# Beta of each head pair turned over by VectorE in blocks of 32, no longer by products on TensorE

## The chip, the cores and the metric

The kernel runs on the eight cores of one Trainium2 chip. The cores don't talk to each other: each one computes its own 32 rows of the prompt and its own sample sequence, with the same program. The metric is the time on the device of the slowest core, in microseconds (us); lower is better. All arithmetic is in 32 bit floats.

## The reference, cut to what matters

One step of a hybrid decoder layer: an input projection, three branches (RWKV-7 time mixing, a gating unit, cross attention to a memory), their gated sum, and a gated MLP with a small convolution. The change lies in the time mixing alone:

```python
kk = kk / jnp.maximum(jnp.sqrt(jnp.sum(kk * kk, axis=-1, keepdims=True)), 1e-12)
a_vec = -kk
b_vec = kk * a_h            # "beta"

def step(S, inp):
    r_t, w_t, k_t, v_t, av_t, bv_t = inp
    sa = jnp.einsum('bhvk,bhk->bhv', S, av_t)
    S = S * w_t[:, :, None, :] + sa[..., None] * bv_t[:, :, None, :] + v_t[..., None] * k_t[:, :, None, :]
    return S, jnp.einsum('bhvk,bhk->bhv', S, r_t)
```

There are 16 heads of 64 channels. The state S of a head is carried over the prompt's 256 rows, and for the sample over 8 rows.

## The kernel before, in words

**The recurrence in chunks.** The scan over rows is replaced by small products. The columns of a frame are cut into 5 chunks of 64: four for the prompt's rows, and a fifth (columns 256 to 319) whose first ten columns hold two empty ones and the sample's eight, with nothing behind them. Two heads lie on the 128 partitions at a time, so there are 8 head pairs, called pair 0 to pair 7 (`j` in the code). For a pair TensorE makes some 27 small steps, most of them ten products of 64x64 (two heads times five chunks): A and B multiply alpha with beta, A2, B2, B4, RT1, RT2, Q, QT, Q2, QT2, QT4 invert the triangular part by repeated squaring, Z0 to Z3 apply the inverse to the pair's columns `zc`, and G, S0, S1, S2, S3, X, y bring the states and the result. Each step writes one of three PSUM banks of a ring (`RING_BANKS`), or bank 7 for the steps of the tail (S1, S2, S3, X, y, mean, var), and is then "taken" out of the bank by VectorE (`chain_take`, `tail_take`) or by ScalarE; `TAKEN_BY` says by whom. TensorE waits for a take before it needs its result and before it uses the bank again. In bank 7 each use waits for the take of the use before (`turn_free`).

**Beta's transpose.** The columns `zc` of a pair hold, per chunk, beta with rows and channels swapped (`ZB` says where), beside columns for the own rows (from step Cb). In the kernel before the swap is a ring step of its own, beT: ten products of beta with an identity (`m_id`) behind A and B, taken by ScalarE with two copies into `zc`. The step Z0 reads `zc` first, and its take writes over it.

**Other transposes.** Three further tiles, alT, vT and kaT, are turned by VectorE already: the event `turn_tile` issues four 32x32-block transposes for each of two heads. `TURN_AFTER` says behind which segment of a pair, and the semaphore `turned` counts them.

**The order.** `plan()` writes one list of events, and every engine walks through it in that order, each doing its own part. A pair is ten segments (`SEGMENTS`); here they are called segment 1 to 10. A segment issues its ring steps, then a tail step of the pair before, then one part of the preparation of the next pair (`PREPARE_AFTER`), then the turned tiles, then extra work (norms of the memory, `mem_add`, `mem_scale`), and last a share of the stream of large weight products (`feed_for`), in proportion to the segment's weight. The large products keep TensorE busy while the small steps' results are taken. Segment 4 has no ring step of its own pair, but the next pair's z, za and ssq. ScalarE's queue holds in segment 5 the exponentials of the next pair (event `logs`, which wait for VectorE's logarithms), and only behind them, in segment 6, the takes of Q and QT.

**The weights.** SyncE's queue streams the weights in units of 1 MB through eight buffers, and more buffers join as the first phase sets memory free; several of these wait for `heads_done`, the last result of pair 7.

**The engines' own waits.** VectorE and ScalarE wait after each instruction for its completion (`Chain.do`).

Of the kernel before, what the change touches and what calls it, by code (L numbers as in the profile page):

```python
# [45 lines left out]
CH = 64  # L46
NC = 5
T = NC * CH
# [37 lines left out]
TAKEN_BY = {"A": "d", "B": "d", "beT": "a", "A2": "a", "B2": "a", "Bk": "d", "RT1": "d", "B4": "a", "Cb": "d", "z": "a", "za": "a",  # L86
# [3 lines left out]
SEGMENTS = [(("A", "B", "beT"), "S1", 3), (("A2", "B2", "Bk"), "S2", 2), (("RT1", "B4", "Cb"), "S3", 2), ((), None, 1),  # L90
# [7 lines left out]
TURN_AFTER = [[], [("alT", 0), ("alT", 1)], [], [], [], [("vT", 0), ("vT", 1)], [("kaT", 0), ("kaT", 1)], [], [], []]  # L98
# [310 lines left out]
def hybrid_step(nc, A, O):  # L409
    ctx = ExitStack()  # L410
    with ctx:
# [267 lines left out]
        def _(pe):  # L679
# [23 lines left out]
            def heads(out, pairs):  # L703

                for m, (a, b) in enumerate(pairs):
                    for h in range(2):
                        r = slice(64 * h, 64 * h + 64)
                        ins = pe.matmul(out[r, :], a[r, :], b[r, :], start=m == 0, stop=m == len(pairs) - 1)  # L708
                return ins
# [10 lines left out]
            def chain_step(name, j):  # L720
# [16 lines left out]
                def turned(a):  # L737
                    for c in range(NC):
                        ins = heads(c_(o, c), [(c_(a, c), const("m_id"))])
                    return ins  # L740

# [15 lines left out]
                def state(c, n, before=None, at=0):  # L757
# [15 lines left out]
                if name in ("XB", "S0", "G"):  # L773

                    pe.wait_ge(S("turned"), 2 * (3 * j + {"G": 1, "XB": 2, "S0": 3}[name]))
# [5 lines left out]
                elif name == "beT":  # L781
                    ins = turned(be[p])
# [303 lines left out]
        def _(act):  # L1086
# [23 lines left out]
            for e in EVENTS:  # L1110
# [57 lines left out]
                elif kind == "ring":  # L1168
# [6 lines left out]
                    zc = zcs[j % 2]  # L1175
                    if name == "beT":
                        ring_done(act, name, j)
                        copy(zc[:, 0:ZB[3] + CH], ring_bank(name, j)[:, 0:4 * CH])
                        copy(zc[:, ZB[4]:ZB[4] + CH], ring_bank(name, j)[:, 4 * CH:T], "taken_act")
                    elif name == "z":  # L1180
# [115 lines left out]
        def _(dve):  # L1296
# [91 lines left out]
            vv.do(dve.memset(stat, 0.0))  # L1388
            dve.wait_ge(S("params_in"), 16)
# [3 lines left out]
            for e in EVENTS:  # L1393
# [86 lines left out]
                elif kind == "turn_tile":  # L1480
                    _, name, h, j = e
                    src, dst = {"vT": (vx[j % 2], v_t), "kaT": (ka[j % 2], ka_t), "alT": (alp[j % 2][:, CH:T], al_t[:, 0:T - CH])}[name]
# [302 lines left out]
```

## Time and profile before

| | us |
|---|---|
| median of 3 runs | 1099.77 (1098.69 to 1101.8) |
| profiled execution | 1097.19 |
| span of its slowest core (core 3) | 1095.4 |
| spans of the eight cores | 1086.0 to 1095.4 |
| TensorE, VectorE, ScalarE busy on that core | 907.1, 374.2, 191.9 |

The span is the time from the first to the last instruction of a core; the profiled execution is 1.8 us longer than the span of its slowest core and 2.6 us shorter than the median. In the rows below, PE is TensorE (PEld its weight loads), DVE is VectorE, ACT is ScalarE, SPq is SyncE's DMA queue. A 32 bit product shows as two instructions, so ten products are a row with "x20". A value in square brackets at the end of a row is the idle time of the engine just before the row's first instruction, and what ended it.

### The profile page before, as it was taken

The page shows a single profiled execution, that of the slowest core. Times are in us where ns is not written, and L with a number is a line of the kernel's source. Part 1 is how long each engine was busy: PE and PEld are TensorE (multiplying, and loading weights), DVE is VectorE, ACT ScalarE, POOL GpSimd, SP SyncE. Part 2 cuts the span into 40 slices and gives each one's busy share as a digit, 9 for nine tenths or more (in the row PEclk, how much of TensorE's full clock was granted, in tenths as well). Part 3 has the DMA queues.
Part 4 walks back from the last instruction along what each step waited for, and adds up shares of the span by engine and source line. Part 5 has one row for each costly group of instructions (what it writes and reads, how often), then busy time and mean ns, then how long its engine had stood idle before and what let it go on. Part 6 is the DMA issues. An engine that isn't in the chain of part 4 may idle for free.

```text
span 1095.4 us, 17129 instructions; the slowest of 8 cores (1086.0 to 1095.4 us)
## 1 busy us (share of the span) xinstructions
PE 907.1 (83%) x7220; PEld 450.4 (41%) x7220; DVE 374.2 (34%) x914; ACT 191.9 (18%) x392; POOL 37.7 (3%) x76
## 2 busy tenths in 40 slices
PE   5998999899999999997999974876976766666665
PEld 2653654465657474754655421221621111111111
DVE  5264632435655474776632101011101110111012
ACT  3121312214141323232312001210000000000001
POOL 0000010000000000000000100000000000000010
PEclk9999999899999999998999998799999999999999
DMA  8969996339596979785869999999999999999996
GB/s 267 323 206 333 340 265 244 118 128 328 190 318 248 293 258 300 248 274 196 268 195 334 315 346 346 343 325 345 347 325 346 345 332 343 345 327 346 341 333 230
DMA packets 48428, 319.17 MB, mean 291 GB/s; under 512 B 6640, under 2 KB 8976, under 8 KB 11104
## 3 DMA queue, kind: packets, MB, share of 16 engines
q1 hardware_dynamic: 44448, 305.90, 82.8%
q0 software_dynamic: 3904, 12.17, 3.6%
q8 instruction: 58, 0.95, 0.4%
q14 instruction: 18, 0.15, 0.1%
HBM read 316.68 MB, written 1.37 MB: 290 GB/s over the span
## 4 chain that ended last, share of the span: by engine, by line
PE 54%; DMA 40%; DVE 3%; issue 1%; ACT 1%; SPq 0%; DVEq 0%; ACTq 0%
PE bank L692 19%; DMA weight_ring<-in_w_up 15%; PE bank L708 10%; DMA weight_ring<-in_w_down 10%; PE bank L893 8%; PE bank L899 5%; DMA rows_and_state<-in_w_out 3%; DMA ends_and_queries<-in_w_down 3%; DMA small<-in_w_up 3%; DMA small<-in_w_down 3%; DMA weight_ring<-in_w_frame 3%; PE bank L877 3%; PE bank L700 1%; PE bank L1009 1%; PE bank L987 1%; PE bank L965 1%
## 5 line engine op out<-in xcount | busy, mean ns | idle before, releaser
L692 PE MATMUL bank<-weight_ring,x_and_work 128*64 128x512 f32 x1312 | 313.0, 608 | 76.1 <-DMA weight_ring<-in_w_up 33.9
L692 PEld LDWEIGHTS bank<-weight_ring,x_and_work 128*64 128x64 f32 x1312 | 85.4, 138 | 268.4 <-issue 156.0
L893 PE MATMUL bank<-x_and_work,weight_ring 128*128 128x266 f32 x288 | 103.7, 445 | 17.0 <-DMA weight_ring<-in_w_frame 12.7
L1304 DVE TENSOR_SCALAR x_and_work<-x_and_work,consts 128x16 f32<-128x16 f32 x11 | 2.6, 236 | 326.1 <-ACT x_and_work L1093 326.1
L1090 ACT ACTIVATE x_and_work<-bank 128x256 f32<-128x256 f32 (+3 forms) x96 | 42.4, 442 | 360.5 <-PE bank L708 150.9
L708 PEld LDWEIGHTS bank<-x_and_work 64*64 64x64 f32 x2240 | 74.8, 136 | 33.5 <-issue 30.2
L708 PE MATMUL bank<-x_and_work 64*64 64x64 f32 x2240 | 85.9, 222 | 0.0
L899 PE MATMUL bank<-x_and_work,weight_ring 128*128 128x266 f32 x256 | 79.3, 392 | 0.0
L893 PEld LDWEIGHTS bank<-x_and_work,weight_ring 128*128 128x128 f32 x288 | 54.8, 207 | 33.1 <-issue 22.4
L1486 DVE STREAM_TRANSPOSE x_and_work<-x_and_work 32x160 f32<-32x160 f32 (+1 forms) x192 | 62.4, 325 | 6.6
L1300 DVE TENSOR_TENSOR x_and_work<-x_and_work 128x320 f32<-128x320 f32 (+3 forms) x98 | 51.8, 529 | 10.8 <-ACT x_and_work L1284 7.8
L899 PEld LDWEIGHTS bank<-x_and_work,weight_ring 128*128 128x128 f32 x256 | 49.6, 194 | 9.3
L708 PE MATMUL bank<-consts,x_and_work 64*64 64x64 f32 (+4 forms) x896 | 39.4, 227 | 0.0
L1093 ACT ACTIVATE x_and_work<-bank 128x512 f32<-128x512 f32 (+1 forms) x23 | 12.9, 560 | 143.1 <-PE bank L700 143.0
L1300 DVE TENSOR_TENSOR x_and_work<-bank,consts 128x320 f32<-128x320 f32 (+1 forms) x32 | 15.2, 475 | 65.9 <-PE bank L708 65.4
L667 POOL DMA_DIRECT2D out_conv_rows<-x_and_work x44 | 21.8, 502 | 427.8 <-ACT x_and_work L1090 427.6
L708 PEld LDWEIGHTS bank<-consts,x_and_work 64*64 64x64 f32 x896 | 32.4, 137 | 7.6 <-issue 7.6
L692 PE MATMUL bank<-consts,x_and_work 128*64 128x512 f32 x88 | 23.0, 643 | 11.8 <-DMA consts<-in_w_up 4.8
L877 PE MATMUL bank<-weight_ring,x_and_work 128*128 128x512 f32 x64 | 31.7, 618 | 0.0
L1300 DVE TENSOR_TENSOR x_and_work<-x_and_work,params 128x496 f32<-128x496 f32 x44 | 29.7, 675 | 1.5
L692 PE MATMUL bank<-rows_and_state,x_and_work 128*64 128x512 f32 x88 | 21.2, 603 | 10.7 <-DMA rows_and_state<-in_w_up 6.9
L692 PE MATMUL bank<-ends_and_queries,x_and_work 128*64 128x512 f32 x88 | 21.2, 602 | 9.9 <-DMA ends_and_queries<-in_w_down 6.7
(276 smaller groups left out, 829.3 us busy)
## 6 DMA issues: line engine op xcount, KB each, us to landing
weight_ring<-in_w_own SPq DMA_DIRECT2D x80, 1024.0 KB, 12.3
weight_ring<-in_w_up SPq DMA_DIRECT2D x49, 1024.0 KB, 33.6
weight_ring<-in_w_down SPq DMA_DIRECT2D x27, 1024.0 KB, 33.8
weight_ring<-in_w_branch SPq DMA_DIRECT2D x21, 1024.0 KB, 12.2
weight_ring<-in_w_frame SPq DMA_DIRECT2D x18, 1024.0 KB, 12.9
weight_ring<-in_w_query SPq DMA_DIRECT2D x8, 1024.0 KB, 8.3
weight_ring<-in_w_out SPq DMA_DIRECT2D x8, 1024.0 KB, 29.2
w_ranks<-in_w_up SPq DMA_DIRECT2D x7, 1024.0 KB, 34.3
```

The costliest lines, as they stand in the source:

```text
L667: pool.dma_start(O["conv_rows"][n, :, g, m, :], u_tok[m % 3][64 * g + s - 1:64 * g + s + 1, :])\
L692: ins = pe.matmul(out[64 * h:64 * h + 64, :], x, w[:, 512 * h:512 * h + 512], start=start, stop=stop)
L700: ins = pe.transpose(out[:, 128 * b:128 * b + 128], src[:, 128 * b:128 * b + 128], ident)
L708: ins = pe.matmul(out[r, :], a[r, :], b[r, :], start=m == 0, stop=m == len(pairs) - 1)
L877: ins = pe.matmul(bank[2 + h][:, :], x_t[:, k, A0:OFF], w[:, 512 * h:512 * h + 512], start=k == 0, stop=k == KD - 1)
L893: pe.matmul(b[0][:, 0:NF], w[:, 0:128], x_t[:, k, 0:NF], start=k == 0, stop=k == KD - 1)
L899: ins = pe.matmul(b[1][:, 0:NF], w[:, 128:256], x_t[:, k, 0:NF], start=k == 0, stop=k == KD - 1)
L965: pe.matmul(bank[r][:, 0:MEM], qk_t[:, k, r, :], mem_t[:, k, :], start=k == 0, stop=k == KD - 1)
L1090: aa.do(act.activation(dst, src, ACT.Copy, **kw), sem)
L1093: aa.turn(act.activation(dst, src, ACT.Copy, **kw), e)
L1300: vv.do(dve.tensor_tensor(o, a, b, op), sem)
L1486: vv.do(dve.transpose(c64(dst)[o, :, 32 * a:32 * a + 32], c64(src)[i, :, 32 * b:32 * b + 32]), "turned" if a and b else None)
```

## The change

Ring step beT goes: its ten products on TensorE and its two copies on ScalarE. In its place `turn_tile` turns beta on VectorE, behind segment 4 (`TURN_AFTER[3]`): for each head four transposes of a 32-row strip over the first four chunks (32x128), and, as the fifth chunk's columns lie elsewhere in `zc` and only its first 32 rows can be other than zero, two transposes of one 32x32 block. That is 12 instructions for a pair. The rows of the fifth chunk that are never written are zeroed once at the start. Z0 now waits for `turned` in place of ScalarE's copies, and the counts of the others that wait for `turned` are moved up by one tile for each pair.

```diff
-TAKEN_BY = {"A": "d", "B": "d", "beT": "a", "A2": "a", ...
+TAKEN_BY = {"A": "d", "B": "d", "A2": "a", ...
-SEGMENTS = [(("A", "B", "beT"), "S1", 3), (("A2", "B2", "Bk"), "S2", 2), ...
+SEGMENTS = [(("A", "B"), "S1", 3), (("A2", "B2", "Bk"), "S2", 2), ...
-TURN_AFTER = [[], [("alT", 0), ("alT", 1)], [], [], [], ...
+TURN_AFTER = [[], [("alT", 0), ("alT", 1)], [], [("beT", 0), ("beT", 1)], [], ...
-                def turned(a):
-                    for c in range(NC):
-                        ins = heads(c_(o, c), [(c_(a, c), const("m_id"))])
-                    return ins
...
-                         "Q": ["RT2", "B"], "QT": ["RT2"], "Z0": ["RT2", "beT", "Cb"], ...
+                         "Q": ["RT2", "B"], "QT": ["RT2"], "Z0": ["RT2", "Cb"], ...
-                if name in ("XB", "S0", "G"):
-                    pe.wait_ge(S("turned"), 2 * (3 * j + {"G": 1, "XB": 2, "S0": 3}[name]))
+                if name in ("Z0", "XB", "S0", "G"):
+                    pe.wait_ge(S("turned"), 2 * (4 * j + {"G": 1, "Z0": 2, "XB": 3, "S0": 4}[name]))
...
-                    if name == "beT":
-                        ring_done(act, name, j)
-                        copy(zc[:, 0:ZB[3] + CH], ring_bank(name, j)[:, 0:4 * CH])
-                        copy(zc[:, ZB[4]:ZB[4] + CH], ring_bank(name, j)[:, 4 * CH:T], "taken_act")
...
+            for p in range(2):
+                vv.do(dve.memset(zcs[p][:, ZB[4]:ZB[4] + CH], 0.0))
...
+                    src, dst = {..., "beT": (be[j % 2][:, 0:4 * CH], zc[:, 0:4 * CH])}[name]
+                    if name == "beT":
+                        for a in range(2):
+                            i, o = slice(64 * h + 32 * a, 64 * h + 32 * a + 32), slice(64 * h, 64 * h + 32)
+                            at = ZB[4] + 32 * a
+                            vv.do(dve.transpose(zc[o, at:at + 32], be[j % 2][i, 4 * CH:4 * CH + 32]))
```

TensorE at the start of pair 6, before. The first row is A and B, the second is beT, the six below are the step S1 of pair 5 in its two parts, and the last is the norm of the memory, which uses bank 7 next:

```order
L708 MATMUL bank<-x_and_work 64x64 x20
L708 MATMUL bank<-consts,x_and_work 64x64 x10
L708 MATMUL bank<-x_and_work,consts 64x64 x2
L708 MATMUL bank<-x_and_work 64x64 x2
L708 MATMUL bank<-rows_and_state,small 64x64 x2
L708 MATMUL bank<-x_and_work,consts 64x64 x2
L708 MATMUL bank<-x_and_work 64x64 x2
L708 MATMUL bank<-small 64x64 x2
L937 MATMUL bank<-rows_and_state,ones 128x256 x2
```

The same place now:

```order
L708 MATMUL bank<-x_and_work 64x64 x20
L708 MATMUL bank<-x_and_work,consts 64x64 x2
L708 MATMUL bank<-x_and_work 64x64 x2
L708 MATMUL bank<-rows_and_state,small 64x64 x2
L708 MATMUL bank<-x_and_work,consts 64x64 x2
L708 MATMUL bank<-x_and_work 64x64 x2
L708 MATMUL bank<-small 64x64 x2
L930 MATMUL bank<-rows_and_state,ones 128x256 x2
```

The ten products are gone, and S1 and what follows it stand directly behind B.

VectorE in segments 4 and 5 of pair 6, before: the take of ssq, one `mem_scale`, the takes of RT2, Ck and X, and the first of the next pair's logarithms:

```order
L1304 TENSOR_SCALAR x_and_work<-bank 128x266
L1309 SCALAR_TENSOR_TENSOR mem_region<-mem_region,params,small 128x256
L1300 TENSOR_TENSOR x_and_work<-x_and_work,bank 128x320
L1300 TENSOR_TENSOR small<-bank,consts 128x64
L1341 TENSOR_TENSOR x_and_work<-x_and_work,bank 128x128
L1309 SCALAR_TENSOR_TENSOR x_and_work<-x_and_work,consts 128x320
```

The same place now:

```order
L1292 TENSOR_SCALAR x_and_work<-bank 128x266
L1479 STREAM_TRANSPOSE consts<-x_and_work 32x32 x2
L1483 STREAM_TRANSPOSE consts<-x_and_work 32x4x32 x4
L1479 STREAM_TRANSPOSE consts<-x_and_work 32x32 x2
L1483 STREAM_TRANSPOSE consts<-x_and_work 32x4x32 x4
L1297 SCALAR_TENSOR_TENSOR mem_region<-mem_region,params,small 128x256
L1288 TENSOR_TENSOR x_and_work<-x_and_work,bank 128x320
L1288 TENSOR_TENSOR small<-bank,consts 128x64
L1329 TENSOR_TENSOR x_and_work<-x_and_work,bank 128x128
L1297 SCALAR_TENSOR_TENSOR x_and_work<-x_and_work,consts 128x320
```

Twelve transposes stand ahead of the takes of RT2, Ck and X and of the logarithms; in the other pairs they stand at the same place, in pair 7 between two pairs of `mem_scale`.

## Rows read from the trace of the kernel before

**Rows 1.** The page's busy tenths in 40 slices of 27.4 us each.
```profile
PE   5998999899999999997999974876976766666665
DMA  8969996339596979785869999999999999999996
```
**Rows 2.** Weight queue at pair 7's end: start, length, instruction; then its wait.
```profile
563.88 0.33 SPq L601 DMA_DIRECT2D small<-in_w_mem_v  x1
...
SPq L601 <- DVE heads_t L1300: 21.4, 1, 21.4
```
**Rows 3.** Waits of TensorE, 120 to 560 us: total, times, longest.
```profile
PE bank L918 <- DVE small L1339: 1.4, 1, 1.4
PE bank L937 <- DVE small L1339: 1.0, 1, 1.0
```
**Rows 4.** Weight loads of TensorE at pair 5: beT's x20, then S1.
```profile
408.41 0.67 PEld L708 LDWEIGHTS bank<-consts,x_and_work 64*64 64x64 f32 x20
409.00 0.20 PEld L708 LDWEIGHTS bank<-x_and_work,consts 64*64 64x64 f32 x4
```
**Rows 5.** TensorE in pair 0, just behind its beT.
```profile
99.89 1.94 PE L692 MATMUL bank<-weight_ring,x_and_work 128*64 128x512 f32 x8 [1.16 <-DMA weight_ring<-in_w_own]
```
**Rows 6.** Transposes on VectorE: alT of pair 4, then vT of pair 3.
```profile
365.71 2.67 DVE L1486 STREAM_TRANSPOSE x_and_work<-x_and_work 32x128 f32<-32x128 f32 x8
...
325.12 2.93 DVE L1486 STREAM_TRANSPOSE x_and_work<-x_and_work 32x160 f32<-32x160 f32 x8
```
**Rows 7.** Pair 0, segments 5 to 7: VectorE, ScalarE, TensorE.
```profile
115.92 0.49 DVE L1300 TENSOR_TENSOR x_and_work<-x_and_work,bank 128x320 f32<-128x320 f32 x1 [2.17 <-PE bank L708]
...
121.57 0.80 ACT L1090 ACTIVATE x_and_work<-bank 128x256 f32<-128x256 f32 x2
...
124.90 1.15 PE L708 MATMUL bank<-x_and_work 64*64 64x64 f32 x32
```
**Rows 8.** Pair 4, segments 5 to 7: VectorE, ScalarE, TensorE.
```profile
378.17 0.49 DVE L1300 TENSOR_TENSOR x_and_work<-x_and_work,bank 128x320 f32<-128x320 f32 x1 [1.44 <-PE bank L708]
...
381.33 1.28 ACT L1196 ACT_TABLE_LOAD   x1 [2.11 <-DVE x_and_work L1300]
...
384.82 0.80 ACT L1090 ACTIVATE x_and_work<-bank 128x256 f32<-128x256 f32 x2
...
387.84 0.86 PE L708 MATMUL bank<-x_and_work 64*64 64x64 f32 x22
```
**Rows 9.** Pair 6, segments 5 to 8, on VectorE, TensorE and ScalarE.
```profile
483.32 0.49 DVE L1300 TENSOR_TENSOR x_and_work<-x_and_work,bank 128x320 f32<-128x320 f32 x1 [1.65 <-PE bank L708]
...
487.83 0.56 DVE L1374 COPY consts<-bank 128x384 f32<-128x384 f32 x1 [0.55 <-PE bank L708]
...
490.22 1.04 PEld L708 LDWEIGHTS bank<-x_and_work 64*64 64x64 f32 x32 [0.85 <-ACT x_and_work L1090]
...
500.46 1.28 ACT L1192 ACT_TABLE_LOAD   x1 [4.59 <-DVE small L1348]
...
502.69 1.12 PE L700 MATMUL bank<-consts,scratch 128*128 128x128 f32 x4 [5.55 <-ACT scratch L1090]
```
**Rows 10.** Pair 7, segments 3 to 6, on VectorE and TensorE.
```profile
528.09 2.05 DVE L1309 SCALAR_TENSOR_TENSOR mem_region<-mem_region,params,small 128x256 f32<-128x256 f32 x4
530.17 0.49 DVE L1300 TENSOR_TENSOR x_and_work<-x_and_work,bank 128x320 f32<-128x320 f32 x1
530.95 0.29 DVE L1341 TENSOR_TENSOR x_and_work<-x_and_work,bank 128x128 f32<-128x128 f32 x1
...
533.44 0.66 PE L700 MATMUL bank<-consts,scratch 128*128 128x128 f32 x4 [0.76 <-ACT scratch L1090]
```
**Rows 11.** TensorE behind short waits, late phase; last, a stretch with its clock.
```profile
851.65 5.44 PE L692 MATMUL bank<-weight_ring,x_and_work 128*64 128x512 f32 x16 [1.97 <-DMA weight_ring<-in_w_down]
...
850.00:855.00 5.00, 3.35 (x10) 0.81 (x12) 0.00 (x0) 0.00 (x0) 0.00 (x0) 0.78 0.98 344
```
**Rows 12.** The same 16 instructions in pair 4, for comparison.
```profile
365.03 3.65 PE L692 MATMUL bank<-weight_ring,x_and_work 128*64 128x512 f32 x16
```

More of the change, by code:

```diff
@@ L83 @@
 N_PRM = _at
-TAKEN_BY = {"A": "d", "B": "d", "beT": "a", "A2": "a", "B2": "a", "Bk": "d", "RT1": "d", "B4": "a", "Cb": "d", "z": "a", "za": "a",
+TAKEN_BY = {"A": "d", "B": "d", "A2": "a", "B2": "a", "Bk": "d", "RT1": "d", "B4": "a", "Cb": "d", "z": "a", "za": "a",
             "ssq": "d", "RT2": "d", "gate": "a", "Ck": "d", "Q": "a", "QT": "a", "Z0": "d", "Q2": "a", "QT2": "a", "Z1": "d",
             "QT4": "a", "Z2": "d", "bonus": "d", "Z3": "d", "XB": "a", "G": "d", "S0": "d"}
-SEGMENTS = [(("A", "B", "beT"), "S1", 3), (("A2", "B2", "Bk"), "S2", 2), (("RT1", "B4", "Cb"), "S3", 2), ((), None, 1),
+SEGMENTS = [(("A", "B"), "S1", 3), (("A2", "B2", "Bk"), "S2", 2), (("RT1", "B4", "Cb"), "S3", 2), ((), None, 1),
             (("RT2", "gate", "Ck"), "X", 2), (("Q", "QT", "Z0"), "y", 2), (("Q2", "QT2", "Z1"), "mean", 2),
@@ L96 @@
                  ["rest"]]
-TURN_AFTER = [[], [("alT", 0), ("alT", 1)], [], [], [], [("vT", 0), ("vT", 1)], [("kaT", 0), ("kaT", 1)], [], [], []]
+TURN_AFTER = [[], [("alT", 0), ("alT", 1)], [], [("beT", 0), ("beT", 1)], [], [("vT", 0), ("vT", 1)], [("kaT", 0), ("kaT", 1)], [], [], []]
 RING_BANKS = (4, 5, 6)
@@ L780, in chain_step @@
                     ins = each(be[p], alp[p])
-                elif name == "beT":
-                    ins = turned(be[p])
                 elif name == "Cb":
@@ L1174, in _ @@
                         continue
-                    zc = zcs[j % 2]
-                    if name == "beT":
-                        ring_done(act, name, j)
-                        copy(zc[:, 0:ZB[3] + CH], ring_bank(name, j)[:, 0:4 * CH])
-                        copy(zc[:, ZB[4]:ZB[4] + CH], ring_bank(name, j)[:, 4 * CH:T], "taken_act")
-                    elif name == "z":
+                    if name == "z":
                         ring_done(act, name, j)
@@ L1481, in _ @@
                     _, name, h, j = e
-                    src, dst = {"vT": (vx[j % 2], v_t), "kaT": (ka[j % 2], ka_t), "alT": (alp[j % 2][:, CH:T], al_t[:, 0:T - CH])}[name]
+                    zc = zcs[j % 2]
+                    src, dst = {"vT": (vx[j % 2], v_t), "kaT": (ka[j % 2], ka_t), "alT": (alp[j % 2][:, CH:T], al_t[:, 0:T - CH]),
+                                "beT": (be[j % 2][:, 0:4 * CH], zc[:, 0:4 * CH])}[name]
+                    if name == "beT":
[3 more added lines that the diff above has]
+                            vv.do(dve.transpose(zc[o, at:at + 32], be[j % 2][i, 4 * CH:4 * CH + 32]))
                     for a in range(2):
```

2 rows, old and new, of the table needs are left out of this document.

## The prediction

> **What bounds the kernel now.** I read the page's slices first, to see where which engine is full. TensorE is at nine tenths or more in most slices of the first 600 us, and the DMA engines are at nine from there to the end [rows 1]. So two phases: first TensorE works through eight head pairs with large products between the small steps, and then 530 us of weights stream in. I then looked for what ties the two together. Late in the first phase the weight queue waits 21.4 us for `heads_t`, the last result of pair 7, and goes on at 563.88 us [rows 2]. From there the stream is never empty. The end is thus the time of pair 7's last result plus a stream that the change doesn't touch: what the pairs gain or lose up to 563.9 us passes to the end in full. In the first phase only waits of TensorE, and work in its own queue, count.
>
> The list of TensorE's waits from 120 to 560 us names few causes. One is VectorE's take of step S1, which is line 1339 [rows 3]: the use of bank 7 that follows S1 waits for it. Such a wait stands in three pairs, 1.0 us in pair 2 and the two shown in pairs 3 and 6. Others are the two long ones of pairs 6 and 7, which I read in the timeline around them [rows 9, 10].
>
> **What goes from TensorE.** beT's ten products start at 408.41 us, the next step's at 409.00 [rows 4]: 0.59 us a pair, 4.7 us for eight. What of it arrives depends on what comes next in the pair.
> - Pairs 2, 3 and 6: behind S1 stands a use of bank 7 that waits for VectorE already, by 1.0, 1.4 and 1.0 us [rows 3]. VectorE there works without a break from its take of A on, and A isn't moved. TensorE comes 0.59 us sooner and waits 0.59 us longer. Gain 0.
> - Pair 0: behind beT TensorE waits 1.16 us for a weight unit [rows 5], in a stretch where the DMA engines are full [rows 1]. The unit doesn't come sooner. Gain 0.
> - Pairs 1, 4, 5 and 7: large products follow, without a wait. Gain 4 x 0.59 = 2.36 us.
>
> ScalarE loses two copies a pair, at a place where VectorE's takes, not ScalarE's, are the late ones: 0. The two memsets lie in the first microseconds, ahead of the weights' arrival: 0. With a step less in the ring, a step behind beT's place waits for another bank's take, but always for one further back than its own operands need: 0. No DMA moves on SyncE's or GpSimd's queue.
>
> **What comes onto VectorE.** Eight transposes of 32x128 take 2.67 us, eight of 32x160 take 2.93 us [rows 6]. So one of 32x128 costs 0.334 us, and 32 columns of it 0.26 / 8 = 0.033 us. The 32x32 ones don't occur before. By that slope one costs 0.334 - 3 x 0.033 = 0.24 us; the bounds are 0.08 (a quarter of 0.334, if time went by columns alone) and 0.334 (no cheaper than four blocks). With 0.24 the block of twelve costs 8 x 0.334 + 4 x 0.24 = 3.63 us, and 3.0 to 4.0 between the bounds. I count 3.65 us, with the gap behind the last. That is more than six times what TensorE spent. The Trainium skill ("VectorE: DVE Perf Modes", Rules for kernel authors) calls VectorE's transpose the fastest for 32x32 blocks. By that rule the swap would be worth making for itself; these rows show it fast only for one block, not for the twelve instructions that a pair needs.
>
> Where it stands matters more. The twelve stand ahead of the takes of RT2, Ck and X and ahead of the next pair's logarithms. VectorE's idle time before RT2's take absorbs a part, and the rest is a delay of all that follows in its queue until it next idles.
> - Pairs 0 to 3: pair 0, the tightest of them, has 2.17 us of such idle time, so 1.5 us of delay. ScalarE's exponentials, which wait for the logarithms, and behind them its takes of Q and QT come that much later: they end at 122.37 us, now 123.9, and step Q2, which needs them, starts at 124.90 [rows 7]. Loss 0.
> - Pairs 4 and 5: 1.44 us of idle time, so a delay of 3.65 - 1.44 = 2.21 us. ScalarE had already waited 2.11 us for the logarithms, so it is delayed in full. Its takes of Q and QT end at 384.82 + 0.80 = 385.62 us, now 387.83, and Q2 starts at 387.84 [rows 8]. The margin is used up. I count 0.1 us in each for the signal between engines, 0.2 in all (0 to 1.0 by the block's bounds).
> - Pair 6: 1.65 us idle, a delay of 2.0 us. Here Q2 waits for ScalarE already, 0.85 us, so TensorE stands 2.0 us longer at 490.2. Part of it is absorbed: TensorE stands 5.55 us at 502.69 anyway, for a copy that is behind ScalarE's root, which waits for VectorE. VectorE has one more idle moment, 0.55 us before Z0's take, and none from there to the root [rows 9]. So the wait at 502.69 ends 2.0 - 0.55 = 1.45 us later. Loss 1.45.
> - Pair 7: VectorE has no idle time before RT2's take. The take of X ends at 530.95 + 0.29 = 531.24 us, now 534.9. The turn of a query tile at 533.44 uses bank 7 after X and so waits for that take [rows 10]. Loss 534.9 + 0.1 - 533.44 = 1.55 us. Q behind it needs RT2's take, which is done by then.
>
> Behind pair 7's Z0 VectorE idles again and TensorE alone goes on to the end.
>
> **The sum.** -2.36 + 0.2 + 1.45 + 1.55 = +0.85 us; with the block at 3.0 us pairs 4 and 5 lose nothing and 6 and 7 0.65 less each, -0.7; with 4.0 all four lose 0.35 to 0.4 more, +2.3. The profiled execution took 1097.19 us, so the changed one should take about 1098.0. The median stood 2.6 us above it: 1099.77 + 0.85, about 1100.6 us. A measurement of this kernel tells apart about 0.3%, 3.3 us, so this is no change.
>
> **Rival 1: the new waits don't appear, and only the gain is left.** The margin in pairs 4 to 7 could be larger than the timeline shows, or the block cheaper, say 2 us, if small transposes hide their fixed part. Then it is -2.4 us, 1097.4; with all eight gains 1095.1. For it speaks that in pairs 0 to 5 VectorE does stand idle in front of RT2's take. Against it: VectorE waits for each instruction's completion, the transposes shown don't overlap, and pair 7 has no idle time there. For more than 0.3% nearly all eight gains must arrive, which the waits at L1339 exclude. Chance 0.17, of it 0.05 for more than 3.3 us.
>
> **Rival 2, the slower side: the clock.** In the late phase TensorE stood 1.97 us, and the 16 instructions behind took 5.44 us, at a granted clock of 0.78 over that stretch [rows 11], where the same 16 take 3.65 us in pair 4 [rows 12]: 1.8 us lost, and it was running at the lower of its two levels, 1.2 GHz, for a while. The change makes new standstills of about 2.0 us in pair 6 and 0.76 + 1.55 = 2.3 us in pair 7, on TensorE's path. The mechanism decides if a standstill of two microseconds suffices there: each drop then costs 1.8 us or more, up to some 3 us in a place where TensorE is denser, so +0.85 + 2 x 1.8 = +4.5 to +6.9, 1104.2 to 1106.6. Against it: waits of 1.0 to 1.4 us in pairs 2, 3 and 6 left no mark. The Trainium skill ("TensorE: Matmul & The Clock Gate", Part 1) says that the clock is gated by how busy the array has been of late. By that rule the drop can come on one core and not on the next, and the slowest counts. Chance 0.18. One drop alone gives +2.7, within 0.3%; that is in the forecast's upper half.
>
> **Rival 3: the weight stream hides all.** If another transfer and not pair 7's last result set the stream's start, nothing would move: 1099.8. The 21.4 us wait speaks against it. Chance 0.1.
>
> **How the numbers follow.** Forecast 0.55 (from -0.7 to +2.7), rival 1 0.17, rival 2 0.18, rival 3 0.1. Range 1096.5 to 1105: from most of rival 1 to the lower half of rival 2, with the spread of the runs before (3.1 us) inside. Faster by over 0.3%: 0.05, from rival 1 with nearly all gains. Slower: rival 2 less the part under 3.3 us, and a little of the forecast with an unlucky median, 0.17. The rest, 0.78, is no change.
>
> **What would show it.** In the changed profile: VectorE about 29 us busier, with twelve transposes a pair of some 3.65 us; 80 products of TensorE fewer; the waits for S1's take 0.6 us longer in pairs 2, 3 and 6; RT2's take without idle time in front, in all pairs; Q2 just waiting in pairs 4 and 5; a wait of TensorE for ScalarE of 2 to 3 us at Q2 of pair 6; a wait of about 2.3 us at the query turn of pair 7; the first weight load behind pair 7 at 564.7 in place of 563.9 us. I am wrong if that load starts more than 2 us away from there, or if it doesn't and the end moves all the same.

## The result, and the profile after

| | before | changed |
|---|---|---|
| median, us | 1100.41 (1098.69 to 1102.55) | 1104.89 (lowest 1101.94) |
| ratio, 95% interval | | 1.0034 (1.0023 to 1.0044) |
| measured a second time | | 1.0028 (1.0013 to 1.0043) |
| profiled execution, span of core 3 | 1097.19, 1095.4 | 1103.03, 1101.2 |

The change costs 0.34%, about 3.7 us, and 3.1 us in the second measurement. The forecast was +0.85 us. In some executions cores of one die show a lower clock and take longer, and the ratios leave these out; of the profiles only that of pairs_0to6 has it, on cores 6 and 7, without which the median of its last stretch is the same. The page of the changed kernel, busy us, share of the span and instructions on core 3:

```profile
PE 905.4 (82%) x7060; PEld 448.1 (41%) x7060; DVE 400.4 (36%) x1012; ACT 187.0 (17%) x376; POOL 37.8 (3%) x76
```

VectorE is 26.2 us busier than the 374.2 us of before. What one transpose costs stands in the groups of VectorE's instructions (count, busy us, mean ns, idle before):

```profile
L1483 DVE STREAM_TRANSPOSE consts<-x_and_work 32x128 f32<-32x128 f32 x64 | 19.4, 303 | 2.2
L1479 DVE STREAM_TRANSPOSE consts<-x_and_work 32x32 f32<-32x32 f32 x32 | 6.5, 203 | 1.1
```

Together 25.9 us in eight pairs. The block of pair 6 in VectorE's timeline (start, length, instruction), and what stands behind it:

```profile
477.28 0.43 DVE L1479 STREAM_TRANSPOSE consts<-x_and_work 32x32 f32<-32x32 f32 x2
477.75 1.30 DVE L1483 STREAM_TRANSPOSE consts<-x_and_work 32x128 f32<-32x128 f32 x4
479.09 0.45 DVE L1479 STREAM_TRANSPOSE consts<-x_and_work 32x32 f32<-32x32 f32 x2
479.57 1.32 DVE L1483 STREAM_TRANSPOSE consts<-x_and_work 32x128 f32<-32x128 f32 x4
480.93 0.48 DVE L1297 SCALAR_TENSOR_TENSOR mem_region<-mem_region,params,small 128x256 f32<-128x256 f32 x1
481.45 0.49 DVE L1288 TENSOR_TENSOR x_and_work<-x_and_work,bank 128x320 f32<-128x320 f32 x1
```

From 477.28 to 480.93 it is 3.65 us, as counted. RT2's take behind it (481.45) has no idle time ahead, where it had 1.65 us [rows 9].

**Where the time went, stretch by stretch.** As a clock for each pair I take a product that every pair has: the first one of z of the next pair (L854, now L847), which TensorE makes in segment 4. Stretch n runs from z of pair n (in segment 4 of pair n-1) to z of pair n+1, and so holds beT of pair n. The last stretch runs from z of pair 7, in segment 4 of pair 6, to the first product of the step `scores` behind pair 7 (L974, now L967). These are its two ends on core 4 of the changed kernel, in TensorE's timeline:

```profile
475.19 0.72 PE L847 MATMUL bank<-scratch,w_ranks 64*128 64x266 f32 x4
...
561.81 1.09 PE L967 MATMUL bank<-x_and_work,ends_and_queries 128*64 128x256 f32 x8
```

That is 86.62 us. Worked out so for all eight cores, the median in us:

| stretch | 1 | 2 | 3 | 4 | 5 | 6 | last |
|---|---|---|---|---|---|---|---|
| before | 63.47 | 80.75 | 55.83 | 61.15 | 54.09 | 51.07 | 82.91 |
| changed | 62.93 | 80.73 | 55.47 | 60.57 | 53.56 | 51.14 | 86.64 |

Pairs 1, 4 and 5 gain 0.54, 0.58 and 0.53 us, pairs 2 and 6 nothing. (Stretch 3 is 55.83 us on every core of before, and 55.48 on every core of the changed kernel. It is 55.48 also in pair_7_only and in the two runs with idle transposes, which leave pair 3 as before, so its 0.36 us isn't the change's. In other runs single cores have 57.17; the last section says where.) The last stretch loses 3.7 us. In this trace all the loss up to the end of the pairs stands there. The waits for S1's take that eat the gain of pairs 2 and 6 are in the list of TensorE's waits from 120 to 560 us on core 3 (total, times, longest), against 1.4 and 1.0 us [rows 3] and 1.0 in pair 2, the last of these:

```profile
PE bank L911 <- DVE small L1327: 1.6, 1, 1.6
PE bank L930 <- DVE small L1327: 1.6, 1, 1.6
PE bank L700 <- DVE small L1327: 1.6, 1, 1.6
```

Two waits of TensorE in the changed kernel open it up, both from its timeline, first pair 6 on core 3:

```profile
488.28 1.15 PE L708 MATMUL bank<-x_and_work 64*64 64x64 f32 x32 [1.83 <-ACT x_and_work L1083]
...
500.12 1.11 PE L700 MATMUL bank<-consts,scratch 128*128 128x128 f32 x4 [4.95 <-ACT scratch L1083]
```

then pair 7 on core 4, the query tile's turn and the next use of bank 7 by such a turn:

```profile
531.35 0.63 PE L700 MATMUL bank<-consts,scratch 128*128 128x128 f32 x4 [2.35 <-DVE x_and_work L1329]
...
540.18 0.63 PE L700 MATMUL bank<-consts,scratch 128*128 128x128 f32 x4 [0.37 <-DVE small L1333]
```

Counted from the stretch's start, pair 6's query turn is at 24.8 us on all cores of the changed kernel and at 23.4 on all of before: +1.4. The turn of pair 7 comes 6.5 us behind the turn before it, where it was 4.9: +1.6. And the next turn follows 8.8 us behind that, where the same two were 7.3 us apart, as on core 4 of before:

```profile
528.43 0.66 PE L700 MATMUL bank<-consts,scratch 128*128 128x128 f32 x4 [0.76 <-ACT scratch L1090]
...
535.72 0.63 PE L700 MATMUL bank<-consts,scratch 128*128 128x128 f32 x4 [0.37 <-DVE small L1345]
```

This third piece, +1.5 us, was not in my sum. The windows of core 4 of the changed kernel show what it is (stretch, its length, busy us of TensorE, granted clock, DMA share, GB/s):

```profile
525.00:530.00 5.00, 4.00 (x52) 1.00 0.60 195
530.00:535.00 5.00, 3.65 (x64) 0.73 1.02 320
535.00:540.00 5.00, 4.81 (x82) 0.93 0.92 313
```

Between 510 and 575 us every core of before has a granted clock of 1.00 in each such window. In the changed kernel seven of the eight cores have a drop behind pair 7's standstill of 2.34 or 2.35 us, and none has one behind pair 6's 1.83 us at Q2. Core 0 shows that TensorE runs at 1.2 GHz for a while, the lower of its two levels:

```profile
530.00:535.00 5.00, 2.65 (x44) 0.96 1.01 355
535.00:540.00 5.00, 5.00 (x60) 0.50 0.91 242
540.00:545.00 5.00, 5.00 (x97) 0.86 0.40 162
```

So on that core the last stretch is 87.9 us. Core 3, the slowest, has 92.2, and is the exception. It had stood for 0.88 us just before, so its wait at the turn is only 1.17 us, and the clock stays at 1.00 up to 540 us. In the middle of Q2 or QT2 it then stands 4.46 us with no releaser in the trace, and the clock falls behind that (0.51 from 540 to 545 us).

```profile
531.84 0.63 PE L700 MATMUL bank<-consts,scratch 128*128 128x128 f32 x4 [1.17 <-DVE x_and_work L1329]
...
541.08 1.11 PE L708 MATMUL bank<-x_and_work 64*64 64x64 f32 x15 [4.46 <-issue]
```

**What arrives at the end.** The first weight load behind pair 7 [rows 2] is at 569.06 us on core 3 and at 563.33 on core 4, and over the eight cores 563.9 us in the mean, where before has 561.6: +2.3. The rest of the span behind that load is 532.1 us on core 3 (1101.2 - 569.06), and was 531.5 (1095.4 - 563.88). In the mean of the eight cores it is 532.4 us, and was 530.2. So the stream behind is nearly what it was on core 3, while 2.2 us in the mean of these two executions arise behind the load; whether they belong to the change isn't shown.

### The profile page after: what moved, and what is told of

Same layout as the page of the kernel before. It is cut to its first block, busy times and chain, and to the rows that moved or that the text cites. A ratio compares the mean times of both kernels' runs of the same rounds, so it can differ in the third digit from the quotient of the medians.

```text
span 1101.2 us, 16883 instructions; the slowest of 8 cores (1092.6 to 1101.2 us)
## 1 busy us (share of the span) xinstructions
PE 905.4 (82%) x7060; PEld 448.1 (41%) x7060; DVE 400.4 (36%) x1012; ACT 187.0 (17%) x376; POOL 37.8 (3%) x76
## 4 chain that ended last, share of the span: by engine, by line
PE 53%; DMA 39%; DVE 5%; issue 2%; ACT 1%; SPq 0%; DVEq 0%; ACTq 0%
PE bank L692 18%; DMA weight_ring<-in_w_up 15%; PE bank L708 9%; DMA weight_ring<-in_w_down 9%; PE bank L886 8%; PE bank L892 5%; DMA rows_and_state<-in_w_out 3%; DMA ends_and_queries<-in_w_down 3%; DMA small<-in_w_up 3%; DMA small<-in_w_down 3%; PE bank L870 3%; DMA weight_ring<-in_w_frame 3%; PE bank L958 2%; PE bank L700 1%; PE bank L1002 1%
## 5 line engine op out<-in xcount | busy, mean ns | idle before, releaser
L692 PEld LDWEIGHTS bank<-weight_ring,x_and_work 128*64 128x64 f32 x1312 | 84.9, 137 | 270.6 <-issue 159.2
L708 PE MATMUL bank<-x_and_work 64*64 64x64 f32 x2240 | 86.6, 223 | 6.3 <-issue 4.5
L708 PE MATMUL bank<-consts,x_and_work 64*64 64x64 f32 (+4 forms) x736 | 34.1, 232 | 0.0
L692 PE MATMUL bank<-small,x_and_work 128*64 128x512 f32 x88 | 22.1, 624 | 11.5 <-DMA small<-in_w_up 6.5
L708 PEld LDWEIGHTS bank<-consts,x_and_work 64*64 64x64 f32 x736 | 27.7, 140 | 7.6 <-issue 7.6
```

What stands on the lines that cost most here:

```text
L692: ins = pe.matmul(out[64 * h:64 * h + 64, :], x, w[:, 512 * h:512 * h + 512], start=start, stop=stop)
```

## The experiments

Theory A: the loss is three things in the last stretch: VectorE's block late in pair 6 (1.4 us), the same in pair 7 (1.6 us), and a drop of the clock that pair 7's standstill brings (1.5 us); the pairs 1, 4 and 5 gain 0.55 us each. Theory B: more work in VectorE's queue costs in every pair alike. Two further rivals came with the runs: that the place and not the clock is slow behind pair 7's turn, and that the block costs nothing wherever VectorE stands idle. The kernels were made from the changed one by a table that says for each pair who turns beta and behind which segment.

All results in one place. The "last stretch" is the median over eight cores with its range in brackets; before has 82.9 (82.8 to 83.3), the changed kernel 86.6 (86.4 to 92.2).

| run | ratio (95% interval) | last stretch, us |
|---|---|---|
| pairs_0to6 | 1.0011 (0.9996 to 1.0026) | 84.3 (83.7 to 85.0) |
| pair_7_only | 1.0016 (0.9998 to 1.0034) | 85.7 (85.3 to 87.1) |
| pairs_0to5 | 0.9995 (0.9981 to 1.0010) | 82.5 (82.0 to 85.9) |
| early_block | 1.0010 (0.9995 to 1.0025) | 83.7 (82.8 to 86.6) |
| late_7_early | 1.0005 (0.9993 to 1.0018) | 83.2 (81.8 to 84.9) |
| no_beta | 0.9984 (0.9972 to 0.9995) | 82.7 (81.2 to 89.1) |
| idle_10_in_7 | 1.0012 (1.0003 to 1.0022) | 84.0 on three cores, 86.0 on five |
| idle_24_in_7 | 1.0052 (1.0038 to 1.0066) | 90.2 (89.3 to 90.4) |
| changed_again | 1.0028 (1.0013 to 1.0043) | 87.8 (86.5 to 89.7) |
| busy_in_7 | 1.0030 (1.0018 to 1.0042) | 86.4 (86.1 to 87.4) |
| early_pairs_busy_in_6 | 1.0024 (1.0011 to 1.0037) | 84.4 (83.9 to 86.8) |
| gain_pairs_busy_in_6 | 0.9974 (0.9964 to 0.9984) | 80.5 (80.5 to 81.3) |

The ratios are wide against effects of 1 to 3 us, the stretches are not: the medians of stretches 4 and 5 agree to 0.1 us between runs that treat the pair alike. So the pieces are read from the stretches, and the ratio says only whether the sum arrives. A median over the cores leaves out, though, what falls on one or two of them, and the time is that of the slowest core.

### Which pairs lose: pairs_0to6, pair_7_only, pairs_0to5

```diff
+BET_BY_TENSOR = (7,)            # pairs_0to6; (0, ..., 6) in pair_7_only; (6, 7) in pairs_0to5
-            for name in names:
+            for name in names + (("beT",) if n == 0 and j in BET_BY_TENSOR else ()):
                 step(name, j)
```

> Beta of pairs 0 to 6 turned by VectorE as in the changed kernel, beta of pair 7 by TensorE's ten products as before. Theory A (the loss sits at the standstill of TensorE in pair 7's query turn, by its wait and by the clock that falls behind it; pair 6 costs 1.45 us, pairs 0 to 5 give 1.6 us): no standstill of 2.3 us in pair 7, no drop of the clock there, and -1.57 + 1.45 = -0.1 us against the kernel before (ratio 0.9999, within 0.9985 to 1.0010). Theory B (VectorE's 29 us of extra queue cost in every pair alike, so seven eighths of the 3.7 us lost remain): +3.2 us, ratio 1.003.

> Beta of pair 7 alone turned by VectorE, pairs 0 to 6 as before. Theory A: 1.55 us of wait, 0.59 us of products saved, and the price of one drop of the clock, which the changed kernel's total leaves at 1.2 (what its trace shows from the middle of pair 6 to pair 7's end) to 2.9 us (all that its total leaves over): +2.2 to +3.8 us, ratio 1.0020 to 1.0035. Theory B: an eighth of 3.7 us, +0.5 us, ratio 1.0004. If the clock is free of the standstill (no drop in the trace): +1.0 us, ratio 1.0009.

> Beta of pairs 0 to 5 by VectorE, of pairs 6 and 7 by TensorE as before. Theory A: three gains of 0.59 us in pairs 1, 4 and 5 less 0.2 us at step Q2 of pairs 4 and 5: -1.57 us, ratio 0.9986. Against the run with pairs 0 to 6 it is 1.45 us less, the price of pair 6. Theory B: six eighths of 3.7 us, +2.8 us, ratio 1.0025.

With pairs 0 to 6 turned by VectorE, pair 6's query turn is at 24.8 us as in the changed kernel, pair 7 has neither the standstill nor the drop, and the last stretch is +1.4 us. With pair 7 alone the query turn is at 23.4 as before, the standstill is 2.34 us and the drop is there on every core, +2.8 us: 1.0 by wait and gain and the clock on top, as theory A wants (+2.2 to +3.8), more than five times theory B's 0.5. With pairs 0 to 5 nothing is lost, and stretches 1, 4 and 5 have their gains (62.86, 60.57, 53.56). The ratios agree with A in their order, but each interval takes in 1, that of pairs_0to6 has its middle at +1.2 us where A had -0.1, and that of pairs_0to5 reaches from -2.1 to +1.1 us around the -1.6 expected. Theory B's ratios for pairs_0to6 and pairs_0to5 (1.003 and 1.0025) lie outside the intervals. Theory B falls.

### Is it the block or its place: early_block, late_7_early

```diff
-TURN_AFTER = [[], [("alT", 0), ("alT", 1)], [], [("beT", 0), ("beT", 1)], [], ...
+TURN_AFTER = [[("beT", 0), ("beT", 1)], [("alT", 0), ("alT", 1)], [], [], [], ...
```

> All eight pairs by VectorE, but the twelve transposes stand in the pair's first segment (behind the takes of A and B and of S1, ahead of the alpha transposes) and not in the fourth. In the trace of the kernel before VectorE stands idle there for some 6 us in pairs 1, 3, 4 and 5, 3.5 us in pair 7, and 0.67 us in pair 6. Theory A (only where the block stands costs anything, not the block): gains of 0.59 us in pairs 1, 4, 5 and 7, nothing lost in pair 7 and no drop of the clock there; pair 6 loses about (3.65 - 0.67 - 1.65) - 0.55 = 0.8 us: -1.6 us, ratio 0.9986. Theory B (28 us more of work on VectorE costs wherever it stands): +3.7 us, ratio 1.0034 as the changed kernel.

> Beta of pairs 0 to 5 by VectorE in the fourth segment as in the changed kernel, of pair 7 by VectorE in its first segment, of pair 6 by TensorE. Theory A (where the block stands decides): three gains of 0.59 us in pairs 1, 4, 5 less 0.1 for Q2, nothing lost in pair 7, 0.59 gained there: -2.2 us, ratio 0.9980; from the middle of pair 6 to the end of the pairs 82.3 us against 82.9 before. If the block in pair 7's first segment delays its Bk or S2 instead: up to 1.5 us lost there, -0.7 us, ratio 0.9994.

Half a miss. In segment 1 the block costs nothing in pairs 1, 3, 4 and 5 (62.74, 55.48, 60.57, 53.50 us), and pair 7's standstill of 2.3 us is gone. But stretch 6 grows from 51.07 to 53.14 us on four cores and to 54.84 on the four others, +2.1 and +3.8 us and not +0.8. VectorE and TensorE on core 4 of early_block say why:

```profile
464.24 1.32 DVE L1493 STREAM_TRANSPOSE consts<-x_and_work 32x128 f32<-32x128 f32 x4
465.59 0.42 DVE L1304 TENSOR_SCALAR small<-bank 128x256 f32<-128x256 f32 x1
466.63 1.75 DVE L1550 RECIPROCAL small<-small 128x256 f32<-128x256 f32 x1 [0.61 <-ACT small L1207]
...
468.44 0.33 PE L718 MATMUL bank<-x_and_work,consts 64*64 64x64 f32 x4 [1.86 <-DVE small L1550]
```

The memory's norm is also in segment 1 of pair 6, and its take (465.59) now stands behind the transposes. Bank 7 comes free only behind that take, ScalarE's root and the reciprocal, and step S2 waits 1.86 us for it on every core. Behind this wait the clock falls on the four cores with 54.84 us (cores 0, 3, 4 and 7) and stays on the others. I had counted VectorE's idle time and overlooked who is queued behind the block there. In late_7_early, where pair 6 is left on TensorE and pair 7 goes early, stretch 6 is 51.13 again, but pair 7's gain of 0.6 us isn't to be seen in the median: between two of its turns TensorE takes 4.7 us where it took 4.35, and four cores have stalls of over 1 us without a releaser. The ratio can't be told from 1; expected was 0.9980, which lies outside its interval.

### The gain alone: no_beta

```diff
-TURN_AFTER = [[], [("alT", 0), ("alT", 1)], [], [("beT", 0), ("beT", 1)], [], ...
+TURN_AFTER = [[], [("alT", 0), ("alT", 1)], [], [], [], ...
-                vv.do(dve.memset(zcs[p][:, ZB[4]:ZB[4] + CH], 0.0))
+                vv.do(dve.memset(zcs[p][:, :], 0.0))
```

> Beta is turned by nobody: neither products nor transposes, so the kernel leaves out the turn of beta and computes step Z0's successors from zeros. It gives the gain alone. Forecast's step (S1's wait takes the gain of pairs 2, 3 and 6, the weight unit that of pair 0): four times 0.59 us, -2.4 us, ratio 0.9978, with 0.5 to 0.6 us less in the stretches of pairs 1, 4, 5 and 7 and no change in those of pairs 2, 3 and 6. Rival (all eight arrive): -4.7 us, ratio 0.9957.

Stretches 1, 4 and 5 are 0.43, 0.57 and 0.59 us shorter, 2 and 6 as before (80.72, 51.07), stretch 3 is 55.48 us on four cores and 57.17 on the four others, and in pair 7 the products' place is 0.6 us shorter (33.1 to 37.6 us in the median core, before 33.9 to 39.0). Only four of the eight gains arrive, as forecast, the ratio means -1.8 us, with -2.4 inside its interval and -4.7 outside. Rival 1 in its full form is excluded.

### Wait or clock: idle_10_in_7, idle_24_in_7

```diff
+                elif kind == "idle_turns":               # pair 7, behind segment 4
+                    for h in range(2):
+                        ... vv.do(dve.transpose(c64(kk)[o, 0:4, ...], c64(be[1])[i, 0:4, ...]))
```

> The kernel before with ten transposes more on VectorE, to a tile that nobody reads, in pair 7 where the changed kernel has its twelve; beta stays on TensorE. Some 3.15 us: TensorE's wait at the query turn should be 1.8 us. If a standstill of 1.8 us leaves the clock alone, as that at pair 6's Q2 did: +1.05 us from the wait and nothing else, ratio 1.0010, stretch from the middle of pair 6 to the end of the pairs 83.9 us. If the place and not the length decides and the clock falls here too: 1.5 us more, 85.5 us.

> The same with twenty-four transposes, some 7.3 us: TensorE's wait at the query turn 5.9 us instead of 0.76. The wait costs 5.2 us. If a drop of the clock costs the same however long the standstill was: 5.2 + 1.5 = +6.7 us, the stretch to the end of the pairs 89.6 us; if it grows with the standstill, more; if the clock had nothing to do with it: +5.2 us, 88.1 us.

This is the cleanest of the runs. Ten transposes that nobody reads make the same standstill of 1.85 us on every core, and the cores part in two: on cores 1, 4 and 7 the clock stays at 1.00, on the five others it falls. Core 1 in TensorE's timeline, then its windows:

```profile
532.51 0.63 PE L712 MATMUL bank<-consts,scratch 128*128 128x128 f32 x4 [1.86 <-DVE x_and_work L1353]
539.77 0.63 PE L712 MATMUL bank<-consts,scratch 128*128 128x128 f32 x4 [0.36 <-DVE small L1357]
```

```profile
530.00:535.00 5.00, 3.14 (x71) 1.00 0.99 379
535.00:540.00 5.00, 4.63 (x82) 1.00 0.94 230
```

Core 0, in the same two views:

```profile
531.54 0.63 PE L712 MATMUL bank<-consts,scratch 128*128 128x128 f32 x4 [1.85 <-DVE x_and_work L1353]
540.26 0.63 PE L712 MATMUL bank<-consts,scratch 128*128 128x128 f32 x4 [0.30 <-DVE small L1357]
```

```profile
530.00:535.00 5.00, 3.46 (x64) 0.77 1.02 312
535.00:540.00 5.00, 4.96 (x81) 0.88 0.96 272
```

One kernel, one standstill: 7.26 us to the next turn without the drop, 8.72 with it. The price of the drop is 1.5 us. The last stretches of the two groups differ by 2.0 us, as the five cores were 0.6 us late already at their second query turn. With twenty-four transposes the standstill is 5.97 us, every core has the drop, and the last stretch is 7.3 us longer than before: 5.2 for the wait and 2.1 more, where 1.5 had been expected. Of these, 1.3 to 1.7 us stand between the two turns (8.6 to 9.0 us against 7.3), and 0.5 in pair 6, whose second turn is that much later than before. So a standstill three times as long makes the drop hardly dearer. The Trainium skill ("TensorE: Matmul & The Clock Gate", Part 1) says that the clock is granted by how busy the array has been of late; that the same wait brings the drop on five cores and not on three agrees with it as far as the cores differ in the short past: the three that kept the clock had their second query turn 29.3 or 29.4 us behind the stretch's start, the five others 29.9 to 30.1, later out of the drop behind pair 6's standstill. That is a coincidence on eight cores and no proof: the standstill also begins at another moment on each core.

### Filling the standstill: changed_again, busy_in_7, early_pairs_busy_in_6, gain_pairs_busy_in_6

```diff
+KEEP_BUSY = {(1, 1, 0): 8}      # busy_in_7; {(0, 0, 0): 20} early_pairs_busy_in_6; {(0, 0, 0): 11} gain_pairs_busy_in_6
...
                 elif kind == "qk_turn":
+                    if (r, c, b) in KEEP_BUSY:
+                        pe.wait_ge(S("branch_out"), 1)
+                        for _ in range(KEEP_BUSY[r, c, b]):
+                            pe.matmul(bank[0][:, 0:256], ident, cst[:, 0:256], start=True, stop=True)
```

> The changed kernel once more, on one chip with the next two. All theories: ratio 1.0023 to 1.0044 as measured first; a drop of the clock behind pair 7's standstill of 2.3 us on every core, the stretch from the middle of pair 6 to the end of the pairs 86.6 us. If the single long stall of TensorE without a releaser (4.5 us on one core in the first trace) belongs to the change, it shows again on a core in the same place; if not, it is elsewhere or missing.

> The changed kernel, with eight products of 128x256 by TensorE ahead of pair 7's waiting query turn, into a bank that is free: some 2 us of work without use, inside the standstill of 2.34 us. The wait for VectorE stays, the standstill is filled. Theory A (the clock's drop is a part of the loss of its own): no drop in pair 7, the eighth turn of a query tile 7.25 us behind the seventh and not 8.8, 1.5 us less than the changed kernel: stretch 85.1 us, ratio 1.0020 to the kernel before. If the stretch behind the turn is slow for another reason (VectorE's longer queue): no difference to the changed kernel.

> Beta of pairs 0 to 5 by VectorE, of 6 and 7 by TensorE, and twenty products of 128x256 (some 5 us) into a free bank ahead of pair 6's first query turn, where TensorE of the kernel before stands 5.55 us and the clock falls on every core. Theory A: the three gains (-1.6 us) and the price of that drop, which by pair 7's is 1.5 to 2 us: -3.1 to -3.6 us, ratio 0.9967 to 0.9972, stretch from the middle of pair 6 to the end 81 us against 82.9, and no core under a granted clock of 1.00 from 485 to 540 us. If the twenty products delay the turn or the drop comes all the same: -1.6 us or less, ratio 0.9985.

The changed kernel gave 1.0028 again, with the drop behind the standstill of 2.34 us on seven cores. On the eighth, core 4, TensorE waits only 1.43 us at the turn and the drop comes behind a stall of 3.09 us without a releaser, as on core 3 of the first trace. In busy_in_7 no core has it: the windows of core 4 read

```profile
530.00:535.00 5.00, 5.00 (x91) 1.00 1.01 256
535.00:540.00 5.00, 4.63 (x72) 1.00 0.96 225
```

and the two turns are 7.23 us apart on this core (531.95 and 539.18) and not 8.8, which is what theory A said of the clock. The time isn't lower all the same, since I mis-sized the filling. A product of floats is two instructions in the rows, and I had taken the time of one. TensorE's timeline on core 4:

```profile
528.39 3.72 PE L961 MATMUL bank<-consts 128*128 128x256 f32 x16
531.95 0.60 PE L711 MATMUL bank<-consts,scratch 128*128 128x128 f32 x4
```

Eight products take 3.72 us (0.465 each) in a standstill of 2.35, so the turn comes 1.1 us later: most of what the clock gave back, the filling took. Three of its cores have also the drop in pair 3 that the last section tells of. In early_pairs_busy_in_6 the twenty take 8.90 us and delay pair 6's turn by 3.2 us, from 23.4 to 26.6. Behind it the clock stays at 1.00, and the next turn follows after 3.8 us instead of 5.8 to 6.4. But the ratio is 1.0024, +2.7 us (1.2 to 4.1), where not even the worse of the two cases written down, -1.6 us, lies in the interval. The last stretch is 1.4 us longer and not 1.9 shorter, because of the delayed turn; and on four cores the clock falls in pair 3, which makes them 1.7 us later, three of them 6.3 us. The last run corrects the size and keeps only the pairs that gain:

> Beta by VectorE only in the three pairs where that gained (1, 4 and 5), by TensorE in the other five, and eleven products of 128x256 into a free bank inside the 5.55 us standstill of pair 6. In the run with twenty they took 0.465 us each and delayed the turn by 3.2 us; eleven are 5.1 us and should delay nothing. Theory A: the three gains, -1.6 us, and the price of pair 6's drop, which that run shows as 26.6 to 30.4 us = 3.8 us between two turns where the kernel before has 5.9: -2.1 us. Together -3.7 us, ratio 0.9966; stretch from the middle of pair 6 to the end of the pairs 80.9 us against 82.9. If the last 0.4 us of the standstill still let the clock fall: -1.6 us, 0.9985. A stall of TensorE without a releaser in pair 7, as in most runs that take products from pairs 0 to 5, would add 1 to 4 us on a core.

Pair 6 of this run on core 3 in TensorE's timeline, with the products that do nothing in the first row, and then the windows around it:

```profile
496.72 5.02 PE L968 MATMUL bank<-consts 128*128 128x256 f32 x22
502.14 0.66 PE L711 MATMUL bank<-consts,scratch 128*128 128x128 f32 x4 [0.40 <-ACT scratch L1105]
```

```profile
500.00:505.00 5.00, 4.60 (x53) 1.00 0.48 202
505.00:510.00 5.00, 4.56 (x44) 1.00 0.54 192
```

The same windows of the kernel before:

```profile
500.00:505.00 5.00, 2.31 (x8) 0.62 0.45 182
505.00:510.00 5.00, 5.00 (x49) 0.70 0.03 3
```

The turn is at 23.4 us, nothing is delayed, and no core falls below 1.00 from 485 to 575 us. The last stretch is 80.5 us on seven cores of eight. The ratio is 0.9974 (0.9964 to 0.9984), 2.9 us faster than the kernel before and with that faster than both. Most of it, 2.4 us of the last stretch, comes from the clock and not from beta: stretches 4 and 5 have their gains (60.57, 53.56), stretch 1 this time hasn't (63.39), and stretch 2, which this kernel leaves alone, is 81.87 us where before had 80.75. The -3.7 us expected lie within the interval (-4.0 to -1.8).

## Why the prediction was right or wrong

- **What bounds the kernel**: right in the main. What the pairs gain and lose, +2.1 us in the medians, moves the first weight load behind pair 7 by 2.3 us in the mean. But I had named a sign of being wrong, that this load starts more than 2 us from 564.7 us, and on core 3 it starts at 569.06: the sign came.
- **Gain only in pairs 1, 4, 5 and 7**: right, 0.53 to 0.58 us each, 0.6 in pair 7. The wait for S1's take in pairs 2 and 6 grew from 1.0 to 1.6 us and took the gain there. In pair 3 it is 1.6 against 1.04 us in the kernels that leave pair 3 alone and have the same stretch of 55.48 us otherwise, so the gain is gone there too. What I had put at nothing beside it is the clock: behind this longer wait it falls on some cores (last section).
- **The block's cost**: right, 3.65 us. The extrapolated 32x32 was 0.203 us, not 0.24, and the 32x128 0.303, not 0.334; the gaps between instructions made up for it. The Trainium skill ("VectorE: DVE Perf Modes", Rules for kernel authors) calls VectorE's transpose the fastest for a 32x32 block within a bank. For the whole of a pair's beta the trace doesn't bear that out: 3.65 us for twelve instructions against 0.59 us for ten products on TensorE.
- **Pairs 0 to 3 lose nothing, 4 and 5 0.1 each**: right. Stretches 4 and 5 shrink by nearly the full gain, and Q2 of pairs 4 and 5 waits for ScalarE by 0.4 us at its weight load.
- **Pair 6 loses 1.45**: right, 1.4. TensorE reaches Q2's start 1.95 us later in its stretch (488.28 - 475.33, before 490.25 - 479.25), counted 2.0, and the query turn absorbs 0.59 (4.95 for 5.54 us), counted 0.55.
- **Pair 7's wait, 0.76 + 1.55 = 2.3**: right, 2.34 to 2.35 us on seven cores, 1.6 us more than before.
- **The step that failed**: "+0.85 us" left the clock out. I had put "one drop alone" at 1.8 us into the upper half of the forecast, and gave the reason "waits of 1.0 to 1.4 us left no mark". That says nothing of 2.35 us. The drop came on every core with that standstill, at pair 7 and not at pair 6, and cost 1.5 us, 2.6 where it lasted longer. The sum with it is -1.65 + 1.4 + 1.6 + 1.5 - 0.6 = +2.25, less 0.3 for another wait of the last stretch that I hadn't looked at (1.03 us, now 0.76); the stretches without the third sum to +2.1. So the likeliest case should have been one drop, which I had priced at +2.7.
- **The rest**: measured were +3.7 and +3.1 us (intervals +2.5 to +4.8 and +1.4 to +4.7), 1 to 1.6 more than the stretches' medians in the first trace. The metric is the slowest core, and single cores lose more than the median. On one core in each of the two traces a stall without a releaser came on top (4.46 and 3.09 us, both in pair 7), and in the second trace the clock fell in pair 3 on two cores (1.7 and 6.3 us). How much of the difference each makes up isn't shown.
- **The chances**: "no change" had 0.78, slower by over 0.3% 0.17. The ratio of 1.0034 lies just beyond the bound with an interval across it. The likeliest case had the sign right and a quarter of the size. The median, 1104.89 us, lies in my range up to 1105 by 0.1 us; that is luck, and it lies there only because the range took in the lower half of rival 2.
- **Rival 2** named the mechanism that was missing; its form with two drops was wrong. Rival 3 is excluded by idle_24_in_7, whose delay of 7.3 us arrives with a ratio of 1.0052, 5.7 us (4.2 to 7.3). Rival 1 is excluded by the waits and by no_beta.

## What to carry to other kernels

When a change lengthens a wait of TensorE, ask for each lengthened standstill whether the clock falls behind it, on how many cores, and put that drop into the sum as a term (here 1.5 to 2.6 us), not into the margin. The slowest core counts, so read every core and not only the median. Where a long standstill can't be avoided, a few products into a free bank, sized from the rows so that they end before the wait does, keep the clock up: that gave 2.4 us here, where taking beta's products away altogether had given 1.8. And before instructions are moved into an engine's idle time, look at what is queued behind them, not only at how long the engine stands idle.

## What the runs showed that I had not expected

- **A drop that comes on one core and not on the next.** The same 1.85 us of standstill in the same place left the clock alone on three cores and not on five; 1.83 us at Q2 of pair 6 left it alone on all 32 cores of the four traces that have this wait (the changed kernel twice, pairs_0to6, busy_in_7).
- **A drop in pair 3, on some cores.** Nine of the traces are of kernels that take pair 3's ten products from TensorE, and in them it waits 1.62 us for S1's take there. On 19 of 70 cores (cores 6 and 7 of pairs_0to6 aside) the clock falls behind this wait, and stretch 3 is 57.17 us in place of 55.48. On 8 of the 19 it falls once more some 40 us later, behind a wait of 0.87 us that every core has, and stretch 4 is 65.14 us in place of 60.57: together 6.3 us on one core. In the five traces of kernels that leave pair 3 to TensorE the wait is 1.04 or 1.39 us, and none of their 40 cores has either. The changed kernel has it in its second trace on cores 0 and 7 and in its first on none. Core 0 of changed_again, and below it core 1, with the same wait and no drop:

```profile
289.78 0.35 PE L911 MATMUL bank<-tiny,consts 128*128 128x1 f32 x2 [1.62 <-DVE small L1327]
...
290.00:295.00 5.00, 5.00 (x18) 0.66 0.30 74
330.00:335.00 5.00, 5.00 (x17) 0.50 0.93 313
```

```profile
292.05 0.35 PE L911 MATMUL bank<-tiny,consts 128*128 128x1 f32 x2 [1.62 <-DVE small L1327]
...
290.00:295.00 5.00, 3.38 (x32) 1.00 0.53 210
330.00:335.00 5.00, 5.00 (x26) 1.00 0.96 331
```

No run lengthens or fills this wait alone, so that the wait is the cause is argued from where the drops stand.
- **Stalls of TensorE without a releaser in pair 7.** Longer than 1 us, they stand on 19 of 80 cores of the ten traces whose kernels have some of the products of pairs 0 to 5 taken out, between 58 and 68 us into the last stretch, and on none of the 32 cores of the four that keep them all (before, pair_7_only and the two with idle transposes). They are 1.1 to 4.7 us long. Two of the ten, busy_in_7 and gain_pairs_busy_in_6, have none either. What they are stays open; a kernel that only shortens TensorE's queue (no_beta) has the longest:

```profile
539.57 1.11 PE L718 MATMUL bank<-x_and_work 64*64 64x64 f32 x15 [4.74 <-issue]
```

I didn't try an experiment on them.
